# ScalarE's px copies, the gate sums and the first x tile in another order, in a two-layer hybrid decoder step

**Trace summary.** How to read it: one execution, slowest core, us unless ns; L and a number is a source line. 1 busy time by engine, 2 the same in 40 slices (tenths; PEclk the granted TensorE clock), 3 DMA queues, 4 the chain that set the end, 5 groups by cost and what they waited for, 6 DMA issues and landing times.

```text
span 3047.5 us, 41134 instructions; the slowest of 8 cores (3030.1 to 3047.5 us)
## 1 busy us (share of the span) xinstructions
PE 2627.1 (86%) x14353; PEld 1258.4 (41%) x14600; DVE 1380.1 (45%) x2461; ACT 839.7 (28%) x1422; POOL 255.1 (8%) x390
## 2 busy tenths in 40 slices
PE   1999999888467699999999999998854868999997
PEld 0444444344223344444444444444431324444443
DVE  0344142666557723414253333255664784333426
ACT  1311101344247510110131110134433753111013
POOL 0000000033311100000000000002331110000000
PEclk9999999999679799999999999999976979999999
DMA  8132031100510142103212122120024004221103
GB/s 177 36 56 35 15 63 27 20 1 8 132 34 1 14 69 56 37 13 63 39 25 42 24 40 42 22 46 1 8 68 97 1 2 77 42 40 24 18 18 115
DMA packets 35511, 125.57 MB, mean 41 GB/s; under 512 B 8432, under 2 KB 8816, under 8 KB 27632
## 3 DMA queue, kind: packets, MB, share of 16 engines
q0 software_dynamic: 15552, 86.66, 16.3%
q1 hardware_dynamic: 19760, 36.27, 3.8%
HBM read 191.60 MB, written 17.98 MB: 69 GB/s over the span
## 4 chain that ended last, share of the span: by engine, by line
PE 74%; DVE 10%; issue 5%; DMA 4%; ACT 4%; another core or an unknown queue 1%; POOL 1%; DVEq 0%; SPq 0%; ACTq 0%; POOLq 0%
PE ps L453 21%; PE ps L458 21%; PE ps L477 20%; PE ps L523 4%; PE ps L549 2%; DMA oCT<-s_F 2%; DVE l_xc L1367 2%; DVE xn L1088 2%; PE ps L393 1%; DMA ph<-l_php 1%; DMA l_xes<-scv 1%; ACT l_tmp L1006 1%; PE ps L715 1%; ACT l_tmp L1011 1%
## 5 line engine op out<-in xcount | busy, mean ns | idle before, releaser
L453 PE MATMUL ps<-xn,r 128*128 128x512 bf16 (+1 forms) x3457 | 703.5, 344 | 24.1 <-DVE xn L1088 15.3
L458 PE MATMUL ps<-xn,r 128*128 128x512 bf16 (+1 forms) x3465 | 702.7, 344 | 2.9
L1111 DVE TENSOR_TENSOR f_h<-f_sg,ps 128x512 bf16<-128x512 f32 (+1 forms) x440 | 262.5, 598 | 968.9 <-PE ps L458 938.0
L477 PE MATMUL ps<-f_h,f_r 128*128 128x512 bf16 (+1 forms) x3456 | 632.9, 343 | 5.2 <-DVE x L1123 1.9
L804 ACT ACTIVATE f_sg<-ps 128x512 f32<-128x512 f32 (+1 forms) x440 | 230.8, 525 | 1460.5 <-PE ps L453 1446.1
L1123 DVE SCALAR_TENSOR_TENSOR x<-ps,x 128x512 f32<-128x512 f32 (+1 forms) x640 | 376.5, 600 | 243.3 <-PE ps L477 224.6
L453 PEld LDWEIGHTS ps<-xn,r 128*128 128x128 bf16 x3520 | 306.6, 98 | 355.8 <-issue 27.0
L458 PEld LDWEIGHTS ps<-xn,r 128*128 128x128 bf16 x3520 | 307.4, 99 | 335.7 <-issue 6.0
L477 PEld LDWEIGHTS ps<-f_h,f_r 128*128 128x128 bf16 x3520 | 302.3, 98 | 335.0 <-issue 2.7
L1088 DVE SCALAR_TENSOR_TENSOR xn<-x,vec,rs 128x512 bf16<-128x512 f32 (+1 forms) x240 | 145.7, 654 | 87.6 <-ACT rs L780 87.6
L523 PE MATMUL ps<-xn,r 128*128 128x512 bf16 (+1 forms) x636 | 142.4, 381 | 42.9 <-DVE h_vw L1222 30.0
(11 more groups left out here) (168 smaller groups left out, 1870.3 us busy)
## 6 DMA issues: line engine op xcount, KB each, us to landing
r<-wgu POOLq DMA_DIRECT2D x44, 1024.0 KB, 14.1
f_r<-wdn POOLq DMA_DIRECT2D x44, 512.0 KB, 8.2
x<-xT SPq DMA_DIRECT2D x4, 2048.0 KB, 11.3
r<-win POOLq DMA_DIRECT2D x8, 1024.0 KB, 15.2
s_F<-sCT SPq DMA_DIRECT2D x16, 512.0 KB, 4.5
oCT<-s_F SPq DMA_DIRECT2D x16, 512.0 KB, 5.7
yT<-x SPq DMA_DIRECT2D x4, 2048.0 KB, 7.8
r<-wlr POOLq DMA_DIRECT2D x4, 1024.0 KB, 15.1
```

The costliest lines, as they stand in the source:

```text
L453: i = pe.e.matmul(pg[:, 0:n], lhsT=wt[:, kc, jj * 128:(jj + 1) * 128], rhs=xn[:, kc, c0:c0 + n], start=(kc == 0), stop=(kc == NKC - 1))
L458: i = pe.e.matmul(pu[:, 0:n], lhsT=wt[:, kc, 256 + jj * 128:256 + (jj + 1) * 128], rhs=xn[:, kc, c0:c0 + n], start=(kc == 0), stop=(kc == ...
L477: i = pe.e.matmul(pt[:, 0:n], lhsT=wt[:, jl % 2, m * 128:(m + 1) * 128], rhs=hg[:, jl, c0:c0 + n], start=(jl == 0), stop=(jl == nj - 1))
L1111: dve.e.tensor_tensor(out=hg[:, jl, c0:c0 + n], in0=sg[u % 2][:, 0:n], in1=ps[(b0 + 2 * u + 1) % 7][:, 0:n], op=ALU.mult).then_inc(dve.don ...
```

**Old kernel.**

| What | Value |
|---|---|
| Time, median of 3 runs | 3046.22 us (3045.41 to 3048.72) |
| The profiled execution's own time | 3048.86 us |
| Span of its slowest core | 3047.5 us (all cores 3030.1 to 3047.5) |
| Granted TensorE clock, mean by core | 0.937 to 0.941 |
| Busy share of the span | PE 86%, DVE 45%, ACT 28%, POOL 8% |
| Chain that ended last, by engine | PE 74%, DVE 10%, issue 5%, DMA 4%, ACT 4% |
| PE busy in 0 to 70 us | 3.86 us, DMA share 0.89 |
| PE busy in 840 to 1072 us (the first RG-LRU stage and its entry) | 154.6 of 232 us |

**Task.**

```python
def trunk(x, W, states):
    for l in range(DEPTH):
        x = x + 0.5 * swiglu(rmsnorm(x, g_ff1[l]), ...)
        mix, new_st = mixer(rmsnorm(x, g_mix[l]), W, l, st)
        x = x + mix
        x = x + 0.5 * swiglu(rmsnorm(x, g_ff2[l]), ...)
    return rmsnorm(x, g_final), states

# mixer, mLSTM part, one chunk: ig, logf are the gate rows
b = jnp.cumsum(logf, axis=-1)
m = jnp.maximum(jnp.max(D, axis=-1), inter)      # D = b_t - b_s + ig_s, causal
num = (s * w_intra) @ v + w_inter * (C0 @ q);  h = num / max(|den|, exp(-m))

# mixer, RG-LRU part
xc = conv_b + sum(xp[:, j:j + T] * cw[j] for j in range(4))   # causal conv of xr
r = sigmoid(xb @ w_rg_a + b_rg_a);  i = sigmoid(xb @ w_rg_x + b_rg_x)
log_a = -8 * r * softplus(-lambda)
h_l = scan(a = exp(log_a), b = sqrt(-expm1(2 * log_a)) * (i * xc))
y_l = rmsnorm(h_l) * gelu(yg)
```

**Change tried.** Three things are put in another order; no arithmetic changes. In the RG-LRU stage ScalarE's px copy and its gelu are separate, and the copies for groups 0 and 1 of the next tile are put ahead of or beside this tile's last square and root; TensorE's norm sum comes one group later. In the heads VectorE's gate work for the next tile is cut in two, at chunks s = 1 and s = 2, the decays come at s = 3, and the turn to columns moves from s = 2 to the end of s = 3. At the start, GpSimd's queue asks for one weight piece, waits until x's first tile is there, and then asks for the rest.

```diff
--- before.py
+++ after.py
@@ -650,8 +650,6 @@
                 if s == 0:
                     pe_gate_rows(l, t + 1)
                 pe_qk(l, t + 1, s)
-                if s == 2:
-                    pe_gate_cols(l, t + 1)
             if c == NCH - 1:
                 pe_hT(l, c - 1)
                 pe_states(l)
@@ -660,6 +658,8 @@
                 pe_upd(l, c)
                 if c > 0:
                     pe_hT(l, c - 1)
+            if t < NTL - 1 and s == 3:
+                pe_gate_cols(l, t + 1)
         pe_hT(l, NCH - 1)
         stage_end(pe, l, "heads")
 
@@ -725,7 +725,7 @@
             for cc in range(4):
                 if t < NTL:
                     pe_lru_in(l, t, cc)
-                if t > 0 and cc == 0:
+                if t > 0 and cc == (1 if t < NTL else 0):
                     pe_lru_norm(l, t - 1)
                 if t < NTL and cc > 0:
                     pe_lru_gates(l, t, cc - 1)
@@ -947,10 +947,9 @@
             if t < NTL - 1:
                 if s == 0:
                     act_gate_rows(l, t + 1)
-                if s == 2:
+                act_q(l, t + 1, s)
+                if s == 3:
                     act_gate_exps(l, t + 1)
-                act_q(l, t + 1, s)
-                if s == 2:
                     act_gate_cols(l, t + 1)
             if c == NCH - 1:
                 act_mix(l, c - 1)
@@ -963,10 +962,10 @@
         act_mix(l, NCH - 1)
         stage_end(act, l, "heads")
 
-    def act_lru_in(l, t, cc):
+    def act_lru_copy(l, t, cc):
         c0, n = TILES[t]
         npr = min(n, TP - c0)
-        px, py = turn(l, "px", t, cc), turn(l, "gelu", t, cc)
+        px = turn(l, "px", t, cc)
         act.wait_ge(pe.done, pe.at("px", l, t, cc))
         if t > 0 or cc >= 2:
             back = (t, cc - 2) if cc >= 2 else (t - 1, cc + 2)
@@ -977,6 +976,10 @@
         if t == NTL - 1:
             act.e.activation(out=xes[:, cc, 3:7, :], in_=px[:, npr:n].rearrange("p (t b) -> p t b", b=NSQ),
                              func=AF.Copy).then_inc(act.done, act.tick("xes", l, t, cc))
+
+    def act_lru_gelu(l, t, cc):
+        n = TILES[t][1]
+        py = turn(l, "gelu", t, cc)
         act.wait_ge(pe.done, pe.at("py", l, t, cc))
         if t > 0:
             act.wait_ge(dve.done, dve.at("hgl", l, t - 1, cc))
@@ -1034,15 +1037,19 @@
 
     def act_lru(l):
         act.wait_ge(d_xes.done, 16 * (l + 1))
+        act_lru_copy(l, 0, 0)
+        act_lru_copy(l, 0, 1)
         for t in range(NTL):
-            act_lru_in(l, t, 0)
-            act_lru_in(l, t, 1)
+            act_lru_gelu(l, t, 0)
+            act_lru_gelu(l, t, 1)
+            act_lru_copy(l, t, 2)
+            act_lru_gates(l, t, 0)
+            act_lru_gelu(l, t, 2)
+            act_lru_copy(l, t, 3)
+            act_lru_gates(l, t, 1)
+            act_lru_gelu(l, t, 3)
             if t >= 2:
                 act_square((l, 1), t - 2)
-            act_lru_gates(l, t, 0)
-            act_lru_in(l, t, 2)
-            act_lru_gates(l, t, 1)
-            act_lru_in(l, t, 3)
             act_lru_gates(l, t, 2)
             act_lru_gates(l, t, 3)
             for cc in range(4):
@@ -1051,8 +1058,13 @@
                     act_root((l, 1), t - 2)
                 if cc >= 1 and t < NTL - 1:
                     act_lru_square(l, t, cc - 1)
-            for cc in range(3 if t < NTL - 1 else 0, 4):
-                act_lru_square(l, t, cc)
+            if t < NTL - 1:
+                act_lru_copy(l, t + 1, 0)
+                act_lru_square(l, t, 3)
+                act_lru_copy(l, t + 1, 1)
+            else:
+                for cc in range(4):
+                    act_lru_square(l, t, cc)
             act_lru_root(l, t)
         for t in (3, 4):
             act_square((l, 1), t)
@@ -1137,7 +1149,6 @@
         npr = min(n, TP - c0)
         nck = 4 if t < NTL - 1 else 1
         w = npr // nck
-        m_at = 4 * t
         dve.wait_ge(act.done, act.at("sp", l, t))
         if t > 0:
             dve.wait_ge(act.done, act.at("E", l, t - 1))
@@ -1155,9 +1166,19 @@
         v.tensor_copy(out=fcar[:], in_=R3[:, npr - 1:npr]).then_inc(dve.done, dve.tick())
         v.tensor_tensor(out=R1[:, 0:n], in0=R1[:, 0:n], in1=R3[:, 0:n], op=ALU.add).then_inc(dve.done, dve.tick())
         dve.wait_ge(dve.done, dve.n)
+        v.tensor_reduce(out=mx[:, 0:nck], in_=R1[:, 0:npr].rearrange("p (s t) -> p s t", t=w), axis=AX,
+                        op=ALU.max).then_inc(dve.done, dve.tick("mx", l, t))
+
+    def dve_gate_rows(l, t):
+
+        v = dve.e
+        c0, n = TILES[t]
+        npr = min(n, TP - c0)
+        nck = 4 if t < NTL - 1 else 1
+        w = npr // nck
+        m_at = 4 * t
         pv = lambda Rt: Rt[:, 0:npr].rearrange("p (s t) -> p s t", t=w)
-        v.tensor_reduce(out=mx[:, 0:nck], in_=pv(R1), axis=AX, op=ALU.max).then_inc(dve.done, dve.tick())
-        dve.wait_ge(dve.done, dve.n)
+        dve.wait_ge(dve.done, dve.at("mx", l, t))
         v.tensor_tensor_scan(out=mref[:, m_at + 1:m_at + 1 + nck], data0=mx[:, 0:nck], data1=mx[:, 0:nck],
                              initial=mref[:, m_at:m_at + 1], op0=ALU.max, op1=ALU.max).then_inc(dve.done, dve.tick())
         if t == NTL - 1:
@@ -1304,6 +1325,7 @@
         for kc in range(NKC):
             dve_norm((l, "mix"), 3, kc)
         dve_gate_sums(l, 0)
+        dve_gate_rows(l, 0)
         dve_k(l, 0, 1)
         dve_gate_decays(l, 0)
         for kc in range(NKC):
@@ -1324,6 +1346,8 @@
                 if s == 1:
                     dve_gate_sums(l, t + 1)
                 if s == 2:
+                    dve_gate_rows(l, t + 1)
+                if s == 3:
                     dve_gate_decays(l, t + 1)
         c0, n, t, lo, s = chunk(NCH - 1)
         dve.wait_ge(d_nt.done, 16 * (l + 1))
@@ -1593,6 +1617,8 @@
                 pool_items(w_gu(l, f, NJP - 1) + NR8)
 
     def pool_program():
+        pool_items(0)
+        pool.wait_ge(d_x[0].done, 16)
         pool_items(NR8 - 1)
         pool.e.dma_start(out=wrg[:], in_=wrg_d[0]).then_inc(d_wrg.done, d_wrg.tick())
         pool.e.dma_start(out=wg[:], in_=wgt_d[0]).then_inc(d_wg.done, d_wg.tick())
```

**Predicted.** The prediction took TensorE, busy 86% of the span, to bound the kernel, so only stretches in which it stands idle could be won back. The terms summed as 3046 - 8 - 12 - 8 = 3018 us, range 3003 to 3038.

**Effect.** The edit saved 0.94% of the run time.

The kernel after takes 3019.52 us (median of 4 runs), against 3047.47 us before (median of 4 too); the ratio is 0.9906, with a 95% interval of 0.9889 to 0.9924, about 29 us less. (One of the four runs fell in a disturbed state and is left out of the ratio; the other three took 3016.49, 3017.28 and 3021.76 us.) The forecast was 3018 us.

What follows compares the result with a forecast made beforehand.

Steps and rivals of the forecast that it cites:

- The opening, forecast 8 us: Start of the kernel: x's first tile ahead of four weight pieces lets the second tile's norm sum run near 71.3, not 79.3.
- I leave the second tile at about 67.6: Start: x's second tile still arrives at about 67.6 us, because the same bytes must come and x took the smaller share.
- The heads, forecast 12 us: mLSTM heads: cutting the 4.5 us burst of gate sums wins back 1.5 to 2 of each 3.75 us wait, 12 net.
- The strongest way that had been named for a slower end: Late gate columns hold back squares, scaled v and GpSimd's copy, some 5 us at eight tile changes; LRU gives nothing; about 3054.
- RG-LRU, forecast 8 us: Both RG-LRU layers: px copy before the root gives about 2.5 and 1.5 us at two early tile boundaries per layer.

**Why the prediction was right, and where it was not.**

The total was right: 3018 us forecast, 3019.5 measured. The three terms behind it were 8 us for the opening, 12 for the heads and 8 for RG-LRU. The traces, as means over the eight cores, give 12.4, 19.3 and -2.5 us. Runs agree: with the new first loads alone the kernel won 13.4 us, the cut of the gate sums is worth 14.6 us (the difference of two ratios), and with the RG-LRU part alone the ratio was 1.0007. Two terms too small made up for one that was not there, and that the total came out so near is luck.

**The main cause.** Two things make the kernel after faster. First, x's first two tiles arrive earlier, since four of the five weight pieces are asked for only behind the first tile: with that alone the kernel took 0.9956 of the time before, and the head stage began 12.1 us earlier (mean of the eight cores). Second, VectorE's gate work for the next tile no longer comes as one burst of 4.5 us. TensorE's q and k products waited 3.8 us behind that burst, and the granted clock fell to the 1.2 GHz level behind the wait, so that sixteen products took 5.0 to 6.5 us for 3.6. With the burst made whole again and all else left as in the kernel after, the time rose from 0.9906 to 0.9954 of before and the two head stages from 400.0 to 415.9 us: 9.1 us of that are waits of TensorE, and 6.8 us are the same work run slower. The waits behind the burst went from 22.7 back to 30.4 us, and the mean of the sixteen products from 4.91 to 5.60 us.

**The opening, forecast 8 us: the mechanism was right, the size was not.** The forecast said that TensorE could do only two column blocks of the first tile and would then stand until the second was squared. It did: it stood 18.17 us. The step that failed is "I leave the second tile at about 67.6". It came at 58.1. Where both queues are full they move about one packet in turn (388 of the weights to 389 of x in 20 us before, 562 to 645 in 30 us after), so the second tile's packets went between those of the weights, and the weights' last 1.15 MB or more came after it; before, all but 0.35 MB of them had gone first. The total moved until the tile was in fell from 11.7 to 10.2 MB. That agrees with the Trainium skill, DMA: Bandwidth & Descriptors, section "Queues, rings and completion order", by which an engine takes turns between its queues a packet at a time. On core 4, norm sum against norm sum, the gain is 17.5 us (79.33 to 61.83); 3.3 us of it went, 1.7 us in eight matmuls at the low clock behind the wait (3.57 for 1.89 us), and about as much when the clock fell once more at the next tile (two groups of eight in 2.76 and 2.75 us), which after happened at two of the tile changes that follow and before at one; 14.2 us were left at the head stage. That the second tile sets the opening was shown by a run: with the weights held back until both tiles had landed, its norm sum ran at 42.8 us and the heads began 13.6 us earlier still.

**The heads, forecast 12 us: right in kind, too small, for two missing reasons.** The forecast counted the wait behind the burst, 1.5 to 2 us of each wait of 3.75. Less than that came back: 3.8 us became 2.0 and 0.8, so 1.0 us for each tile, and 30.0 us of waits became 22.7. Yet the two head stages won 19.3 us (mean of the eight cores; 21.4 on core 4). The first step that is missing is TensorE's wait at the turn of the gate rows to columns. The forecast had the late columns only as a cost, but TensorE had waited there for the decays and the exponentials, 8.1 us in the two stages, and after it waited 0.8 us. With the burst whole and the columns late it waited 3.2 us. The second is the clock: behind three waits of 3.8 us on core 4 sixteen products took 6.5, 5.3 and 6.4 us instead of 3.6, so 1.7 to 2.9 us more (behind the first, the granted clock was 0.57 over 7 us), which is up to three quarters of the wait again. Behind a wait of 2.0 us the clock held in 11 cases of 48 on the eight cores (in one of them the granted clock was 1.00) and fell in part in 37 (in one of them 0.72; 5.30 us). The clock is the smaller part: TensorE ran 5.9 us less in the two stages, and its waits fell by 13.4 us. The Trainium skill, TensorE: Matmul & The Clock Gate, section "Part 1: The HAM clock gate (the "warmup" mystery)", says that the low clock is the default and that activity lifts it; the trace agrees, with 0.57 behind the long wait and 1.00 in the chunk without one.

The strongest way that had been named for a slower end, late gate columns holding back the tile change by 5 us each, did not come: the chunk behind the columns kept its 10.2 us. Only in the last tile did TensorE's waits for GpSimd's copy of the state grow, from 0.9 to 3.9 us in both stages together. The 3054 us given for that way do not follow from its terms either: 3046 - 8 - 12 + 40 is 3066. What the late columns gave in time is too small to tell: with them, the RG-LRU part and the first loads, but the burst whole, the kernel took 0.9954 of before, and with the first loads alone 0.9956. In those two runs the head stages took 415.9 and 418.1 us and the RG-LRU stages 459.9 and 458.8 us.

**RG-LRU, forecast 8 us: wrong in its result.** The forecast said that ScalarE's copy at the tile boundary could go before the root, which would give 2.5 and 1.5 us at two boundaries of each layer. The copy went there, and the boundaries gave 2.7 and 1.1 us. The step that failed is to have left the rest of the tile as it was. The same edit put ScalarE's copy of px of group 2 ahead of the gates of group 0, and that copy waits for TensorE's px products, which come behind the gate products. VectorE's gated product and all that follows it started later, and the stretch from the first convolution to the first scan grew by 2.2, 0.9, 0.8 and 1.1 us. With the gates put first again and the early copies kept, most of this came back (25.5, 26.1, 25.8 and 26.8 us, for 25.5, 26.1, 26.2 and 26.1 before), the two stages became 5.3 and 4.5 us shorter (means of the eight cores), and the kernel took 3009.1 us. So about the forecast 8 us were there to be had, and the order inside the tile spent them.

Three things stay open. Why the clock fell behind most waits of 2.03 us and not behind others isn't settled by these traces. Neither the late gate columns nor the cut of the gate sums was tried with nothing else changed, so how the two share the gain of the heads is known only for the cut with the columns late. And TensorE's norm sum and ScalarE's squares, which also moved in the RG-LRU stage, were not put back by themselves.

**What to carry to other kernels.**

Cut a burst on a helper engine when it lets TensorE stand for some microseconds, and price the wait with the clock behind it: here 3.8 us of waiting cost 1.4 to 2.9 us more in the products that followed, in all 48 cases on the eight cores, and a wait cut to 2.0 us still cost 1.7 us in 37 of 48. Look too for the waits that a later place takes away, and not only for those that it may bring: the late turn to columns removed 7.3 us of them. A stage is read on all cores before its gain is told: core 4 won 21.4 us in the heads and the mean of the eight 19.3. When an instruction is moved ahead in an engine's own order, look at what it waits for, and not only at whom it serves: everything behind it inherits that wait. A load that shares the DMA engines with another gets its turns by packets, so it may be slowed, but it need not wait for the other to end; to get it early, hold the other back.

**What the runs showed of the hardware.**

- Two queues that are both full moved about equal numbers of packets (388 and 389 in 20 us before; 562 and 645 in 30 us after), whatever the packets' size. So x, with 2.0 KB packets, got 22% (0.80 of 3.59 MB) and 24% (1.32 of 5.45 MB) of the bytes in these stretches.
- Of waits of the same 2.03 us of TensorE, one left the granted clock at 1.00 and another was followed by 0.72 over six microseconds. On the eight cores 37 of 48 were followed by sixteen products in 5.30 us and 11 by sixteen in 3.61 us; behind the 48 waits of 0.8 us they all took 3.61 us. Behind 3.81, 3.81 and 3.82 us in the first head stage before, sixteen products took 6.48, 5.29 and 6.39 us, so the price of the same wait differs by more than a microsecond.
- The same stage varies from kernel to kernel where nothing was changed: the heads in the old order took 207.7 to 211.4 us on core 4 in three kernels, and the sample pieces at their end 52.7 to 60.1 us. A gain of 2 us in one stage of one trace says little.
